# Gates in token layout, another placement of head 0's delta-rule steps, query products of 264 columns, and a rearranged last period and final norm

**Profiler page.** The page is one execution under the profiler, slowest core; times in us unless marked ns, Lnnn a source line. Parts: engine busy times, 40 slices in busy tenths (PEclk is TensorE's granted clock), DMA queues, the critical chain, the costliest instruction groups (busy, mean ns, idle before and its releaser), DMA issues.

```text
span 1267.6 us, 16285 instructions; the slowest of 8 cores (1255.7 to 1267.6 us)
## 1 busy us (share of the span) xinstructions
PE 1142.0 (90%) x5952; PEld 952.0 (75%) x5952; DVE 772.1 (61%) x1968; ACT 504.1 (40%) x887; POOL 409.6 (32%) x320
## 2 busy tenths in 40 slices
PE   5376678599999999999999999999999999999795
PEld 3354457487888788888888888888888888887673
DVE  3898976944854486448644771378136813681676
ACT  6666553132523242324333432343233323332654
POOL 1212222421345134512441254115511451144334
PEclk9798889789999999999999999999999999999898
DMA  8989804333155314531453133113411341139474
GB/s 270 317 272 300 293 9 125 95 99 92 43 149 142 99 43 114 169 101 42 112 163 116 43 103 106 49 43 100 109 44 40 98 118 36 48 92 241 139 256 137
DMA packets 61041, 157.48 MB, mean 124 GB/s; under 512 B 7305, under 2 KB 7305, under 8 KB 55457
## 3 DMA queue, kind: packets, MB, share of 16 engines
q1 hardware_dynamic: 60962, 156.44, 40.9%
HBM read 155.30 MB, written 1.12 MB: 123 GB/s over the span
## 4 chain that ended last, share of the span: by engine, by line
PE 74%; DVE 14%; DMA 5%; ACT 4%; issue 2%; POOL 0%; SPq 0%; ACTq 0%; DVEq 0%; POOLq 0%
PE ps L654 49%; PE ps L702 5%; DVE ada L1187 4%; PE ps L699 2%; DMA ada<-in_w_mod 2%; PE ps L850 2%; PE ps L756 2%; PE ps L742 2%; DMA own_raw<-in_w_own 2%; PE ps L828 1%; DVE small L1377 1%; PE ps L816 1%; PE ps L752 1%; ACT ada L900 1%; PE ps L771 1%
## 5 line engine op out<-in xcount | busy, mean ns | idle before, releaser
L654 PE MATMUL ps<-h_hi,wr_hi 128*128 128x512 f32 x1008 | 341.0, 420 | 41.1 <-DVE h_lo L1200 30.2
L569 POOL TENSOR_TENSOR wr_lo<-w_raw,wr_hi 128x512 fp32r<-128x512 f32 x120 | 160.8, 1340 | 509.5 <-ACT wr_hi L916 509.5
L654 PE MATMUL ps<-h_lo,wr_hi 128*128 128x512 f32 x1008 | 317.8, 397 | 0.0
L654 PE MATMUL ps<-h_hi,wr_lo 128*128 128x512 f32 x1008 | 314.3, 393 | 0.0
L654 PEld LDWEIGHTS ps<-h_hi,wr_hi 128*128 128x128 f32 x1008 | 175.4, 192 | 75.8 <-issue 51.6
L574 POOL TENSOR_TENSOR own_lo<-own_raw,own_hi 128x512 fp32r<-128x512 f32 x128 | 166.9, 1316 | 182.4 <-ACT own_hi L924 181.9
L654 PEld LDWEIGHTS ps<-h_hi,wr_lo 128*128 128x128 f32 x1008 | 191.5, 190 | 44.1
L654 PEld LDWEIGHTS ps<-h_lo,wr_hi 128*128 128x128 f32 x1008 | 191.8, 190 | 42.7
L924 ACT ACTIVATE own_hi<-own_raw 128x512 fp32r<-128x512 f32 x128 | 80.2, 630 | 197.1 <-DMA own_raw<-in_w_own 194.2
L1021 ACT ACTIVATE small<-ps 128x128 f32<-128x128 f32 x64 | 17.7, 277 | 250.9 <-PE ps L771 250.9
L916 ACT ACTIVATE wr_hi<-w_raw 128x512 fp32r<-128x512 f32 x120 | 74.9, 625 | 70.4 <-DMA w_raw<-in_w_main 70.3
(11 more groups left out here) (242 smaller groups left out, 1858.6 us busy)
## 6 DMA issues: line engine op xcount, KB each, us to landing
ada<-in_w_mod SPq DMA_DIRECT2D x32, 1024.0 KB, 14.7
own_raw<-in_w_own SPq DMA_DIRECT2D x128, 256.0 KB, 4.0
w_raw<-in_w_main SPq DMA_DIRECT2D x126, 256.0 KB, 2.7
mixed<-in_w_gate SPq DMA_DIRECT2D x64, 256.0 KB, 3.3
wo_raw<-in_w_out SPq DMA_DIRECT2D x32, 512.0 KB, 9.4
x_rows<-in_x_all SPq DMA_DIRECT2D x8, 1024.0 KB, 17.1
rows_bc<-rows_scratch SPq DMA_DIRECT2D x16, 512.0 KB, 5.8
own_raw<-in_w_main SPq DMA_DIRECT2D x6, 256.0 KB, 10.2
```

Of the source, the lines that this page charges most:

```text
L569: pool.tensor_tensor(wr_lo[:, i % W_RING, :, :], w_raw[:, i % W_RING, :, :], wr_hi[:, i % W_RING, :, :].bitcast(F32), ALU.subtract).then_i ...
L654: mm = pe.matmul(half(to, g), w, half(h[:, kt, :], g), start=(kt == 0 and n == 0), stop=(kt == KT - 1 and n == 2))
```

**Old kernel.**

| | before |
|---|---|
| median of 3 runs | 1268.13 us (1267.12 to 1273.0) |
| profiled execution | 1269.31 us |
| span of its slowest core (all cores: 1255.7 to 1267.6) | 1267.6 us |
| TensorE matmul busy | 1142.0 us, 90% |
| VectorE busy | 772.1 us, 61% |
| ScalarE busy | 504.1 us, 40% |
| GpSimd busy | 409.6 us, 32% |
| mean granted TensorE clock of that core | 0.967 |
| mean DMA rate | 124 GB/s |
| share of TensorE in the chain that ended last | 74% (VectorE 14%, DMA 5%, ScalarE 4%) |

**Reference program.**

```python
D_MODEL, SEQ, CHUNK = 2048, 1024, 64
FOX_HEADS = GDN_HEADS = 8            # head dimension 128

def reference(...):
    c_act = jax.nn.silu(c)
    mod = c_act @ w_ada[l] + b_ada[l]
    shift, scale, gate = jnp.split(mod, 3, axis=-1)
    h = rmsnorm(x, norm_g[l]) * (1.0 + scale[:, None, :]) + shift[:, None, :]
    p = h @ w_in[l]
    fq, fk, fv, fz, ff, gq, gk, gv, gz, ga, gb = split_cols(p)
    fox_o = forgetting_attention(fq, fk, fv, ff, b_fgate[l], fox_qn_g[l], fox_kn_g[l])
    fox_o = fox_o * jax.nn.silu(fz)
    gdn_o = gated_deltanet(gq, gk, gv, ga, gb, conv_w, A_log, dt_bias, norm_g)
    gdn_o = gdn_o * jax.nn.silu(gz)
    mixed = jnp.concatenate([fox_o, gdn_o], axis=-1)
    x = x + gate[:, None, :] * (mixed @ w_out[l])
    return rmsnorm(x, final_g)

# forgetting_attention: F = cumsum(log_sigmoid(ff + b_f)) over the tokens,
#   softmax(q k^T * scale + F_q - F_k) v, causal, with RMSNorm on q and k
# gated_deltanet: causal depthwise conv of 4 taps and SiLU on q, k, v;
#   g = -exp(A_log) * softplus(a + dt_bias), beta = sigmoid(b);
#   per chunk: cumsum of g, a unit lower triangular solve, then a scan over the
#   chunks that carries a 128x128 state; RMSNorm of the output
```

**Modification.**

- The gates' rows go back through TensorE to token layout (24 columns for each of 8 blocks of tokens, 192 columns on 128 partitions) ahead of the softplus arithmetic. The cumulative sums, 1 + 8 scans before, are matmuls with a triangular matrix of ones.
- Head 0's delta steps stand in slots 12 to 14 and 23 instead of 16 to 19 and 25, steps 18 to 23 in slots 28 to 32 instead of 26 to 28, and its scan catches up by slot 40. Its key norm of the attention comes 4 slots later.
- `h_lo` and `h_hi` lie in one tensor, and an own step multiplies the query's hi weight by both in one matmul of 264 columns; the lo weight times `h_hi` is added to the second half, and VectorE adds the two halves once a head.
- In the last period the loads and splits of the first 8 tiles of `w_out` have places of their own between slots 19 and 32, later splits are one slot earlier, and the loads of x, of the gate and of `final_g`, all in slot 34 before, stand in slots 39, 45 and 51.
- In the final norm GpSimd does nothing; VectorE multiplies quarters 0 and 1 by `final_g` before the norm is known and ScalarE scales them, and VectorE does both factors of quarters 2 and 3 in one instruction afterwards.

```diff
...
+        H_END, W_END = KT * SEQ, KT * SEQ + W_RING * HALF
+        lo_hi = sb("lo_hi", [P, 2, W_END + OWN_RING * HALF], F32R, main)
+        h_lo, h_hi = (lo_hi[:, i, 0:H_END].rearrange("p (k s) -> p k s", k=KT) for i in range(2))
+        wr_lo, wr_hi = (lo_hi[:, i, H_END:W_END].rearrange("p (a b c) -> p a b c", a=W_RING, b=4) for i in range(2))
+        own_lo, own_hi = (lo_hi[:, i, W_END:].rearrange("p (a b) -> p a b", a=OWN_RING) for i in range(2))
...
-            return {16: (0, 1, 2, 3), 18: (17, 4, 5, 6), 19: range(7, 15), 25: (15,), 26: (18, 19), 27: (20, 21),
-                    28: (22, 23)}.get(slot, (slot - 5,) if slot > 28 else ())
+            return {12: (0, 1, 2, 3), 13: (17, 4, 5, 6), 14: range(7, 15), 23: (15,), 28: (18,), 29: (19,), 30: (20,),
+                    31: (21,), 32: (22, 23), 33: (24,), 34: (25, 26), 35: (27,), 36: (28, 29), 37: (30,),
+                    38: (31, 32), 39: (33,), 40: (34, 35)}.get(slot, (slot - 5,) if slot > 40 else ())
+
+        def k_late(m):
+            return 0 if m else 4
...
+        WO_FIRST_LOADS = (19, 21, 23, 25, 27, 28, 29, 30)
+        WO_FIRST_SPLITS = (23, 25, 26, 27, 28, 30, 31, 32)
+
+        def wo_loads(slot):
+            if slot >= 33:
+                return (slot - 25,) if slot - 25 < 2 * KT else ()
+            return (WO_FIRST_LOADS.index(slot),) if slot in WO_FIRST_LOADS else ()
+
+        def wo_splits(slot):
+            if slot >= 37:
+                return (slot - 29,) if slot - 29 < 2 * KT else ()
+            return (WO_FIRST_SPLITS.index(slot),) if slot in WO_FIRST_SPLITS else ()
...
-                        if 19 <= slot < 27:
-                            load_wo(slot - 19)
-                        if slot == 34:
+                        for q in wo_loads(slot):
+                            load_wo(q)
+                        if slot == 39:
                             sp.wait_ge(own_used, KT * H)
                             sp.dma_start(y[:, :], x_own).then_inc(x_again, 16)
+                        if slot == 45:
                             sp.wait_ge(gate_stored, 16 * CHUNKS)
-                            sp.dma_start(gate_all[:, :], gate_dram.to_broadcast([P, D])).then_inc(gate_in, 16)
+                            sp.dma_start(gate_all[:, :], gate_dram.to_broadcast([P, D])).then_inc(gate_all_in, 16)
+                        if slot == 51:
                             sp.dma_start(fg_all[:, :], final_g.to_broadcast([P, D])).then_inc(final_g_in, 16)
-                        if slot >= 33 and slot - 33 + 8 < 2 * KT:
-                            load_wo(slot - 33 + 8)
                     chain_loads(m, slot)
-            for ch in range(CHUNKS):
-                sp.wait_ge((y_done_dve, y_done_act)[ch % 2], ch // 2 + 1)
+            for ch in (0, 2, 1, 3):
+                sp.wait_ge((y_done_act, y_done_dve)[ch // 2], ch % 2 + 1)
...
-            pool.wait_ge(final_g_in, 16)
-            for ch in range(CHUNKS):
-                pool.wait_ge(y_added, 2 * ch + 2)
-                pool.tensor_tensor(half(y_scaled, ch), half(y[:, :], ch), half(fg_all[:, :], ch), ALU.mult)\
-                    .then_inc(y_gained, 1)
...
-                for n, (w, h) in enumerate(((hi, h_hi), (hi, h_lo), (lo, h_hi))):
-                    pe.matmul(to[:, 0:P + HALO], w[:, 0:P], h[:, kt, OWN0 - HALO:SEQ], start=(kt == 0 and n == 0),
-                              stop=(kt == KT - 1 and n == 2))
+                own_q = lo_hi[:, :, kt * SEQ + OWN0 - HALO:(kt + 1) * SEQ]
+                pe.matmul(to[:, 0:2 * (P + HALO)], hi[:, 0:P], own_q, start=(kt == 0), stop=False)
+                pe.matmul(to[:, P + HALO:2 * (P + HALO)], lo[:, 0:P], h_hi[:, kt, OWN0 - HALO:SEQ], start=False,
+                          stop=(kt == KT - 1))
...
-                    if m == 0 and slot == GATES_SLOT:
+                    if m == 0 and slot == GATES_TURN:
                         pe.wait_ge(consts, CONSTS)
-                        pe.wait_ge(gates_dve, GATES_ROWS)
+                        pe.wait_ge(gates_act, 1)
                         for j in range(NB):
-                            mm = pe.transpose(blk(mAB, j)[:, 0:96], blk(g_u[0:96, :], j), ident[0:96, 0:96])
+                            mm = pe.transpose(gate_in[:, j * GATES:(j + 1) * GATES], blk(g_u[0:GATES, :], j),
+                                              ident[0:GATES, 0:GATES])
+                        mm.then_inc(gates_turned, 1)
+                    if m == 0 and slot == GATES_SUM:
+                        pe.wait_ge(dve_consts, 8)
+                        pe.wait_ge(gates_dve, 2 + 6 + 2)
+                        pe.matmul(mD[:, 0:H * NB], upto[:, :], gate_log[:, :, 32:32 + H], start=True, stop=True)
+                        for j in range(NB):
+                            mm = pe.matmul(blk(mAB, j)[0:32 + H, :], gate_log[:, j, 0:32 + H], upto[:, :],
+                                           start=True, stop=True)
                         mm.then_inc(gates_turned, 1)
...
+            def gates_first():
+
+                rows = slice(0, GATES)
                 act.wait_ge(begin_used, BEGIN - 1)
                 act.wait_ge(gates_dve, 2)
                 act.activation(g_u[rows, :], mAB[rows, :], ACT.Identity, bias=gatecol[rows, 1:2],
                                scale=gatecol[rows, 0:1]).then_inc(gates_act, 1)
-                act.activation(gatecol[rows, 2:3], gatecol[rows, 2:3], ACT.Exp).then_inc(gates_act, 1)
-                act.wait_ge(gates_act, 1)
-                act.activation(g_nt[rows, :], g_u[rows, :], ACT.Abs).then_inc(gates_act, 1)
+
+            def gates_logs():
+
+                act.activation(a_exp, a_exp, ACT.Exp).then_inc(gates_act, 1)
+                act.wait_ge(gates_turned, 1)
+                act.activation(gate_part(0), gate_in, ACT.Abs).then_inc(gates_act, 1)
                 act.wait_ge(gates_act, 3)
-                act.activation(g_nt[rows, :], g_nt[rows, :], ACT.Exp, scale=-1.0).then_inc(gates_act, 1)
-
+                act.activation(gate_part(0), gate_part(0), ACT.Exp, scale=-1.0).then_inc(gates_act, 1)
                 act.preload_act_table_set("natural_log")
                 act.wait_ge(gates_dve, 3)
-                act.activation(kdec[rows, :], gv[rows, :], ACT.Ln).then_inc(gates_act, 1)
-                act.wait_ge(gates_act, 5)
-                act.wait_ge(gates_dve, 4)
-                act.activation(gv[rows, :], kdec[rows, :], ACT.Exp, scale=-1.0).then_inc(gates_act, 1)
+                act.activation(gate_part(2), gate_part(1), ACT.Ln).then_inc(gates_log, 1)
...
+                act.wait_ge(gates_turned, 2)
+                act.activation(g_u[32:32 + H, :], mAB[32:32 + H, :], ACT.Copy).then_inc(gates_act, 1)
...
+                    act.activation(q_raw[:, :], to[:, 0:P + HALO], ACT.Copy).then_inc(q_raw_lo, 1)
+                    if m:
                         act.wait_ge(scan_o, m)
                         act.wait_ge(own_turned, m)
-                    act.activation(gq, to[:, HALO:HALO + P], ACT.Copy, scale=convw[:, m, 0, TAPS - 1:TAPS])\
-                        .then_inc(q_first, 1)
...
+                    act.wait_ge(q_raw_sum, m + 1)
+                    act.activation(gq, q_raw[:, HALO:HALO + P], ACT.Copy, scale=convw[:, m, 0, TAPS - 1:TAPS])\
+                        .then_inc(q_first, 1)
...
-            def gates_rows():
-                rows = slice(0, 96)
-                r, e, w, ln = g_u[rows, :], g_nt[rows, :], gv[rows, :], kdec[rows, :]
+            def gates():
+                e, w, ln, r = (gate_part(i) for i in range(4))
+                inverse = e
                 done = [2]
 
                 def step(ins):
@@ -1249,33 +1298,45 @@
 
                 dve.wait_ge(gates_act, 4)
                 step(dve.tensor_scalar(w, e, 1.0, None, ALU.add))
-                step(dve.scalar_tensor_tensor(out=e, in0=w, scalar=-1.0, in1=e, op0=ALU.add, op1=ALU.subtract))
-                dve.wait_ge(gates_act, 6)
-                step(dve.scalar_tensor_tensor(out=e, in0=e, scalar=-1.0, in1=w, op0=ALU.mult, op1=ALU.mult))
-                step(dve.tensor_tensor(ln, ln, e, ALU.add))
-                step(dve.scalar_tensor_tensor(out=r, in0=r, scalar=0.0, in1=ln, op0=ALU.max, op1=ALU.add))
-                step(dve.scalar_tensor_tensor(out=gatecol[rows, 3:4], in0=gatecol[rows, 2:3], scalar=-1.0,
-                                              in1=gatecol[rows, 0:1], op0=ALU.mult, op1=ALU.mult))
-                step(dve.tensor_scalar(r, r, gatecol[rows, 3:4], None, ALU.mult))
-                fox_rows = blocks(g_u[0:H, :])
-                step(dve.tensor_tensor(fox_rows, fox_rows, valid_sb[0:H, :].unsqueeze(2).to_broadcast([H, NB, P]),
-                                       ALU.mult))
-                step(dve.tensor_tensor_scan(g_u[0:H, :], ones[0:H, 0:1].to_broadcast([H, SEQ]), g_u[0:H, :], 0.0,
-                                            ALU.mult, ALU.add))
```

(117 more changed lines are left out.)

56 lines of the change are left out of this document (29 added, 27 removed).

**Effect.** Change in run time: -1.0%.

| | before | after |
|---|---|---|
| median of 4 runs on the same chip | 1267.62 us (1266.67 to 1273.0) | 1254.85 us (1254.33 to 1256.29) |
| span of the slowest core | 1267.6 us | 1253.0 us |
| TensorE matmul busy | 1142.0 us | 1135.9 us |
| VectorE, ScalarE, GpSimd busy | 772.1, 504.1, 409.6 us | 766.0, 506.7, 402.8 us |

The ratio is 0.9895, with a 95% interval of 0.9871 to 0.9919: 12.8 us faster, where 26 were forecast.

A forecast was written before the change was run, and what follows sets the result against it. TensorE, busy for 90% of the span, was taken to bound the kernel. Savings of 7 + 14 + 3 + 2 = 26 us gave 1242 us, with 1229 to 1257 in 8 cases of 10.

The forecast's parts named there:

- Own steps: Query products of the 128 own steps: 264 plus 132 columns take 0.22 us instead of 0.28, saving 7 us.
- Head 0: First head: solve starts earlier, is due later; TensorE's wait and low clock go, 17 us, less 3 given back: 14.
- a way to end slower: 264-column product gives nothing, head 0's wait moves to slots 12 to 14, final_g's load delays w_out: 1275 us; slower 0.03.
- Last period: End of the last head: earlier splits largely remove idle time and low clock, but w_out loads set the pace: 3 of 6 us.
- Final norm: With GpSimd out of the way, additions of 2.38 and 1.34 us fall towards 0.7; less two multiplications, 2 us.

**Why the prediction was right in direction and twice too large.**

**The main cause.** The change made the kernel 12.8 us faster, and 10 us of that come from one edit, the query product of 264 columns. With that product alone taken apart into two of 132 again, the kernel took 1265.66 us, 0.9973 of the kernel before (0.9952 to 0.9994); the change as a whole stands at 0.9895. The product takes one matmul with its weight load, 0.10 us, out of each of the 128 own steps (own steps are the query and gate products of a core's own tokens). Everything else, for which 19 us had been forecast, gave 3.4 (1 to 6 by the intervals), and heads 1 to 3 alone lost 0.6 us each by it, for a reason that stays open.

**Own steps: forecast 7 us, measured 10.** The direction was right and the term too small. The forecast priced 264 columns by the per-column cost of a 384-column product and expected 0.22 us a step instead of 0.28; the trace has 0.18 (0.12 and 0.06). It missed that the cost of short matmuls is not in their columns. Three of 132 columns take 0.06, 0.11 and 0.12 us, and eight of 64 columns, with weights of 128x128 too, take 0.89, 0.11 each. Their weight loads stand 0.11 us apart, so a short matmul behind another short one costs about 0.11 us whatever its columns. Taking one away saves 0.10 x 128 = 13 us at most; a period of heads 4 to 6 shows 1.4 us (127.7 to 126.3), seven of which are 10. The last head shows none of it: from its slot 16 to the end the kernel takes 129.6 us, and 129.5 with the product taken apart. In the Trainium skill, the page "TensorE: Matmul & The Clock Gate", section "Back-to-back issue gap", says that the spacing in a stream of weight loads and matmuls is set by both of them, and gives about 81 ns for 128 columns. The trace agrees with the rule and differs in the figure, 0.11 us for these fp32r products.

**Head 0: forecast 14 us, measured some 3 beside the own product.** This is the step that failed. The forecast said that the solve starts five slots earlier and is due two slots later, so TensorE's 12.4 us of waiting and the 10 us at half clock would go, at a price of 3 us for short waits and for slots with two scan steps. The solve did start 10.8 us earlier (208.0 instead of 218.8, median of the cores) and ended 9.7 earlier, but the price was far more than 3: the lengths of head 0's stretches (slots 0 to 16, 16 to 32, 32 to 48) changed by +6.4, -22.5 and +10.0 us. Together they took 148.6 us before, 142.5 after, and 145.1 with the own product taken apart. Four things stood against it.

- The wait for the solve did not go: 6.0 us of it are left, where 11.8 stood before (medians of the cores). The forecast took TensorE to come to this step later by two slots. It came 3.1 us earlier (234.0 instead of 237.1), since two other waits (6.9 us on core 4) and some half clock between slot 16 and this step had gone as well. The solve with its copies takes 31.8 us (208.7 to 240.5 on core 4), and TensorE's own work on slots 16 to 28 only 27 (one slot of 1.4 and twelve of 2.14), 26 of them in that time. Around this wait and the short one behind it TensorE was again granted half clock (1.2 instead of 2.4 GHz), twice for 10 us on core 4; over slots 16 to 32 it was 17 us, 30 before (medians).
- The decay rows go out to memory and come back, 2.1 and 6.4 us, ahead of the first step. TensorE waited 6.3 us for that in slot 13; it had waited 4.4 in slot 18 before (both on core 4). With other data read in their place, ahead of the store, that wait is 1.3 us, slots 0 to 16 take 35.8 us instead of 42.3, and the kernel takes 1250.92 us: 4 us. The forecast had this as a way to end slower, a wait that only moves to slots 12 to 14; it came, for a part.
- With steps 18 to 23 two to four slots later, slots 32 to 48 grew by 10.0 us. TensorE stood idle there for 5.3 us instead of 0.8 and was busy for 5.6 us more, with 190 matmuls instead of 176 and, on seven of eight cores, half clock for 3.4 us. Put back in their old slots, with all else as changed, the steps give 9.4 us back there and cost 5.6 in slots 16 to 32. The spans of cores 0 to 3 are then 3.8 us shorter on average, so the late placement lost about that much, though TensorE then waits 11.1 us for the solve. Of the idle time 2.8 us (core 4) lie in four slots whose second scan step waits for VectorE. Three ScalarE table loads of 1.28 us account for at most 2 of the 10 us: with the key norm ahead of the SiLU five cores took 42.7 us instead of 44.7, three 44.1 to 44.3.
- Between the solve and the first update of the inverse, VectorE now had four pieces of the gate sum instead of two, and waited for loads: 10.0 us, before 3.5. Moving them away closed that gap to 3.3 us and gained nothing (1256.48 us), since the solve then took 35.2 us instead of 30.6, with 5.1 us more of GpSimd's work beside it (18 instead of 13 instructions). In the Trainium skill, "SBUF — State Buffer", section "Who interferes with whom", says that a VectorE instruction with two inputs in SBUF contends with a GpSimd instruction that reads SBUF. The trace agrees: the solve's pairs of products take 0.31 us alone and 1.38 or 1.44 with a split beside them.

**Last period: forecast 3 us, no gain seen.** TensorE's wait for the split mixed rows did shrink (from 2.9 to 0.3 us on core 4), and the output projection took 70.0 us instead of 71.8. But slots 16 to 32 of the last head took 48.7 instead of 45.6: the early splits of `w_out`, 2.4 us each on GpSimd, stand ahead of the own weights' splits, and TensorE waits for those (1.7 to 3.7 us on the cores read). From slot 16 to the end the two kernels take the same, 129.4 and 129.6 us. With the old placement put into the changed kernel it is 132.3, so the rearrangement by itself is worth 2.7, near the forecast, though the timed ratios (0.9915 and 0.9895) overlap. A part of what took this and the own steps' saving away again is in the granted clock. From slot 16 to the last matmul TensorE was at half clock for 5.1 us before, 10.2 after, and 11.9 with the old placement in the changed kernel (medians of the cores). Matmuls take twice as long then (in head 0 six of 512 columns took 2.91 us instead of 1.55), so half of the difference, some 2.6 and 3.4 us, is lost by it (an estimate). Why more such stretches came is not settled. The chain there also rests on a load of `w_out` that took 14 us from issue to landing, and a placement that meets the loads at another moment may wait elsewhere; that is a guess.

**Final norm: forecast 2 us, measured 0.6.** The second to fourth additions fell to 0.7 us as forecast, but the first stayed at 2.17: GpSimd's last split of `w_out`, 3.27 us, still runs beside it. The two multiplications by `final_g` that VectorE took over, 0.69 us each, had been counted.

The range held the time (1229 to 1257), near its upper end. That was in part luck: the own steps brought 3 us more than counted, and without these the time would have lain outside. The sum failed by adding the gains of its places as if each were the only limit: in head 0 three waits (for the rows' trip, the solve and the update behind the gate pieces) lie one behind the other, and shortening one gives way to the next.

**What to carry to other kernels.**

Before you count a wait as gone, lay the length of the chain behind it (here a solve of 31.8 us) against the work that the other engine has for that time once its other waits are gone too (here 26 us), and look for what else stands in the in-order queues on that path. Price the work that a later due time pushes into the next stretch (here 10.0 us where 3 had been allowed). Count short matmuls in a row by the piece, not by the column: two that share their weights are worth joining. An engine's work that is moved out of the way of one instruction can land beside another that it slows, so follow where it goes.

**What the runs showed of the hardware.**

- In a row of short fp32r or fp32 matmuls, each with a weight load of 128x128, one takes about 0.11 us to the next for 64, 128 and 132 columns, and one of 264 takes 0.12. A product of 132 columns right behind one of 264 or 512 took 0.06.
- Of three products of 132 columns the first two had the same weights; each still had a weight load of its own.
- ScalarE's table load takes 1.28 us, and the next function starts 0.01 us behind it. The Trainium skill, "ScalarE: Activation LUTs", section "What ACT_TABLE_LOAD costs", gives 1283 ns for the load and 1380 ns more for a drain. The first agrees; in the lines shown the load at 274.37 follows an instruction that ended at 274.35, so no drain of that length was seen here.
- GpSimd's splits of 128x512, 1.3 us each, slowed VectorE's solve beside them by nearly their own length: a pair of small products took 1.38 us instead of 0.31, and 5.1 us more of GpSimd's work went with 4.6 us more of solve.
